# Taking the first two weight tiles after a norm together, in a four-layer transformer kernel

### What does this kernel compute?

```python
mod   = silu(c) @ w_mod[l] + b_mod[l]          # six vectors: shift, scale, gate, twice
a     = rms_norm(h, g1) * (1 + scale1) + shift1
mix   = mixer(a @ w_in, context keys and values from the normed context)
h     = h + gate1 * mix
b     = rms_norm(h, g2) * (1 + scale2) + shift2
h     = h + gate2 * (square(relu(b @ w_ff1)) @ w_ff2)
```

### Which lines change?

- `first_tiles` takes the place of `first_tile`. Two tiles after a norm go together: chunk by chunk for the first four chunks, both tiles; then the other four of tile 0, then those of tile 1. For each chunk the two products with `a_h` come first, behind a wait for `a_h` alone; the product with `a_l` waits for `a_l`. It is used in `b1_in` (one tile in layer 0, two in layer 1), `m_in`, `s_in` and `ff1` of all four layers.
- The first norm of layers 1 and 3 goes in two passes, all latent chunks, then all context chunks. The context pass is made inside the input projection: in `b1_in` two chunks in each of steps 1 to 4, in `s_in` all eight in step 1. Both stand behind the rounding or splitting of the next weight tile.
- `s_in` takes two query tiles first, then keys (the first that needs the context), values and the third query tile.
- In `steps_of` on DVE, step 1 of every phase splits the next weight tile before its `mod_tile`.
- In `ff1` of layer 1 the four keys begin at steps 2, 6, 10, 14 where they began at 0, 4, 8, 12.
- In the opening PE sums the squares before it takes block 2, ACT makes the inverse root ahead of its copy, and tiles 0 and 1 are rounded and split at other chunks of the first norm.

The core of the diff:

```diff
@@ -119,7 +120,8 @@
         nt = cols // P
         base = dict(layer=layer, block=block, l=l, cols=cols)
         phase("aux", **base)
-        phase("norm", final=False, which=0, width=ALL, splits=KC, **base)
+        passes = 2 if l == 1 else 1
+        phase("norm", final=False, which=0, width=ALL, passes=passes, splits=KC * passes, **base)
...
-            phase("s_in", tiles=(2, 4, 2, 2, 2), extra={2: turns(8, 9), 3: turns(0, 1), 4: turns(2, 3)}, **base)
+            phase("s_in", tiles=(2, 2, 2, 4, 2), extra={2: turns(0, 1), 3: turns(8, 9), 4: turns(2, 3)}, **base)
...
         in_ff1, at1, in_ff2, at2 = {
             0: (blocks(0, 10, 12) + blocks(1, 0, 6), range(16), blocks(1, 6, 12) + blocks(2, 0, 2), range(16)),
-            1: (blocks(2, 2, 4), range(0, 16, 4), blocks(2, 4, 6), range(1, 16, 4)),
+            1: (blocks(2, 2, 4), range(2, 16, 4), blocks(2, 4, 6), range(1, 16, 4)),
...
+            def both_parts(form, st, w, j, k):
+
+                n = form.get("n", 256)
+                if form["stays"]:
+                    stat = [form.get("view", view8)(x)[:, k, P * j:P * j + P] for x in w]
+                    mov = [x[:, k, 0:n] for x in (a_h, a_l)]
+                    return (stat[0], mov[0]), (stat[1], mov[0]), (stat[0], mov[1])
+                stat = [x[:, k, P * j:P * j + P] for x in (a_h, a_l)]
+                mov = [view8(x)[:, k, :] for x in w]
+                return (stat[0], mov[0]), (stat[0], mov[1]), (stat[1], mov[0])
+
+            def first_tiles(need, *tiles):
+
+                ws = [tile(st) for st, _ in tiles]
+                outs = [[bank(st["u"] + j)[:, 0:form.get("n", 256)] for j in range(st["units"])] for st, form in tiles]
+
+                def chunk(i, k):
+                    st, form = tiles[i]
+                    kw = dict(skip_group_check=True)
+                    pe.wait_ge(s_xh, need + k + 1)
                     if k == KC // 2:
                         second_half(st)
-                    for j in range(n_units):
-                        if token_major:
-                            mm = product(outs[j][:, 0:256], [x[:, k, P * j:P * j + P] for x in (a_h, a_l)],
-                                         [view8(x)[:, k, :] for x in w], k == 0, k == KC - 1)
-                        else:
-                            mm = product(outs[j][:, 0:n], [view(x)[:, k, P * j:P * j + P] for x in w],
-                                         [x[:, k, 0:n] for x in (a_h, a_l)], k == 0, k == KC - 1)
+                    for j in range(st["units"]):
+                        a, b, _ = both_parts(form, st, ws[i], j, k)
+                        nc.tensor.matmul(outs[i][j], a[0], a[1], start=(k == 0), stop=False, **kw)
+                        nc.tensor.matmul(outs[i][j], b[0], b[1], start=False, stop=False, **kw)
+                    pe.wait_ge(s_xl, need + k + 1)
+                    for j in range(st["units"]):
+                        c = both_parts(form, st, ws[i], j, k)[2]
+                        mm = nc.tensor.matmul(outs[i][j], c[0], c[1], start=False, stop=(k == KC - 1), **kw)
                         if k == KC - 1:
                             mm.then_inc(s_unit, 1)
-                mod_unit(st)
+
+                joint = range(KC // 2) if len(tiles) == 2 else ()
+                for k in joint:
+                    for i in range(2):
+                        chunk(i, k)
+                for i, (st, _) in enumerate(tiles):
+                    for k in range(len(joint), KC):
+                        chunk(i, k)
+                    mod_unit(st)
 
             def row_products(st):
 
...
@@ -847,8 +875,8 @@
                     row_products(b0)
                     mod_unit(b1)
                     turn_rows(b0)
+                    first_squares()
                     row_products(b2)
-                    first_squares()
                     turn_rows(b2)
                     mod_unit(b3, columns=1)
...
                 elif kind == "b1_in":
-                    first_tile(ph["steps"][0], ph["x"] - KC, token_major=True)
-                    for i, st in enumerate(ph["steps"][1:], 1):
+                    steps = ph["steps"]
+                    tok, chans = dict(stays=False), dict(stays=True, n=cols)
+                    if ph["l"] == 0:
+                        first_tiles(ph["x"] - KC, (steps[0], tok))
+                    else:
+                        first_tiles(ph["x"] - 2 * KC, (steps[0], tok), (steps[1], chans))
+                    for i, st in list(enumerate(steps))[1 + ph["l"]:]:
                         w, u = tile(st), st["u"]
+                        if i == 5:
+                            pe.wait_ge(s_xl, ph["x"])
...
                 elif kind == "ff1":
-                    first_tile(ph["steps"][0], ph["x"] - KC)
-                    for st in ph["steps"][1:]:
+                    steps, chans = ph["steps"], dict(stays=True, n=cols)
+                    together = 2 if True else 1
+                    first_tiles(ph["x"] - KC, *((st, chans) for st in steps[:together]))
+                    for st in steps[together:]:
...
-                    first_tile(ph["steps"][0], ph["x"] - KC, False, gate_view)
-                    for i, st in enumerate(ph["steps"][1:], 1):
+                    first_tiles(ph["x"] - KC, (ph["steps"][0], dict(stays=True, n=ALL, view=gate_view)),
+                                (ph["steps"][1], dict(stays=True, n=ALL)))
...
@@ -1139,11 +1177,14 @@
                             mean_square(b // 4 - 1)
                     values(2 * MH - 1)
                 elif kind == "s_in":
-                    first_tile(ph["steps"][0], ph["x"] - KC, width=ALL)
-                    for i, st in enumerate(ph["steps"][1:], 1):
+                    steps, chans = ph["steps"], dict(stays=True, n=LAT)
+                    first_tiles(ph["x"] - 2 * KC, (steps[0], chans), (steps[1], chans))
+                    for i, st in enumerate(steps[2:], 2):
                         w, u = tile(st), st["u"]
-                        for j in range(st["units"]):
-                            if i == 1:
+                        if i == 2:
+                            first_tiles(ph["x"] - KC, (st, dict(stays=True, n=ALL)))
...
+            def rounded_norm(ph, j):
+
+                k, parts = norm_item(ph, j)
+                act.wait_ge(s_nrm, ph["nrm"] + j + 1)
+                for s, c in parts:
+                    ins = nc.scalar.activation(a_h[:, k, c], nrm[:, j % 2, c], ACT.Identity,
+                                               bias=mod[:, ph["layer"] % 2, 24 * ph["which"] + k, s:s + 1])
+                ins.then_inc(s_xh, 1)
...
@@ -1320,36 +1370,39 @@
                     act.wait_ge(s_ctxld, 16)
                     for k in range(KC):
                         nc.scalar.activation(first_sq[:, k, :], h[:, k, :], ACT.Square).then_inc(s_sqf, 1)
+                    act.wait_ge(s_sqm, 1)
+                    inverse_root(rs[:, 0:ALL], PS[:, 4, 0:ALL]).then_inc(s_rstd, 1)
                     copy_rows(1)
+                    round_w(0)
...
+                        if first and k == 5:
+                            round_w(1)
                 elif kind == "b1_in":
                     nt = cols // P
                     for i, st, u in steps_of(ph):
+                        if ph["l"] == 1 and 1 <= i < 5:
+                            for j in range(2):
+                                rounded_norm(plan[plan.index(ph) - 1], KC + 2 * (i - 1) + j)
...
                 elif kind == "s_in":
                     for i, st, u in steps_of(ph):
-                        for j in range(2 if i >= 2 else 0):
-                            copy_unit(u + j, sq_[:, 2 * (i - 2) + j, :], slice(0, LAT), scale=QSCALE)
+                        if i == 1:
+                            for j in range(KC, 2 * KC):
+                                rounded_norm(plan[plan.index(ph) - 1], j)
+                        for j in range(2 if i in (0, 1, 4) else 0):
+                            copy_unit(u + j, sq_[:, 2 * min(i, 2) + j, :], slice(0, LAT), scale=QSCALE)
...
@@ -1723,6 +1779,8 @@
 
             def steps_of(ph):
                 for i, st in enumerate(ph["steps"]):
+                    if i == 1:
+                        split_w(st["s"] + 1)
                     for key, ks in st["parts"]:
                         last = [None, None] if ks[0] == 0 else last
                         mod_tile(key, st, last, ks)
...
+            def context_norm(ph, first, last):
+
+                for j in range(KC + first, KC + last, 2):
+                    scaled(ph, j)
+                    scaled(ph, j + 1)
+                    rest_norm(ph, j)
+                    rest_norm(ph, j + 1)
...
+                            rest_norm(ph, k)
+                        if k + 2 < KC:
+                            scaled(ph, k + 2)
+                        if first and k in (0, 5):
+                            split_w(k // 5)
                 elif kind == "b1_in":
                     for i, st, u in steps_of(ph):
```

(4 more changed lines are left out.)

108 lines of the change are left out of this document (52 added, 56 removed).

### What does the profiler show before the change?

How to read it: one execution, slowest core, us unless ns; L and a number is a source line. 1 busy time by engine, 2 the same in 40 slices (tenths; PEclk the granted TensorE clock), 3 DMA queues, 4 the chain that set the end, 5 groups by cost and what they waited for, 6 DMA issues and landing times.

```text
span 2338.5 us, 31005 instructions
## 1 busy us (share of the span) xinstructions
PE 2212.2 (95%) x12366; PEld 1841.6 (79%) x12366; DVE 1638.2 (70%) x2366; ACT 891.1 (38%) x1351; POOL 674.5 (29%) x439
## 2 busy tenths in 40 slices
PE   5999999999999979999999799988999999999998
PEld 1887668778888768888998586766888888858997
DVE  5665566987768975666779786769876774685443
ACT  2323333232233332344444346752223332374444
POOL 0001110223344620212257302312333456202244
PEclk8999999999999979999999799998999999999999
DMA  9422124446565553345656352214655552713552
GB/s 306 144 91 63 63 74 163 160 144 200 161 215 184 167 167 117 98 128 163 209 201 222 109 181 74 72 37 144 198 177 201 182 189 79 154 37 120 182 182 76
DMA packets 268023, 341.12 MB, mean 146 GB/s; under 512 B 31056, under 2 KB 181464, under 8 KB 267624
## 3 DMA queue, kind: packets, MB, share of 16 engines
q1 hardware_dynamic: 266704, 334.92, 44.8%
q10 hardware_dynamic: 1176, 4.23, 0.6%
HBM read 338.04 MB, written 1.08 MB: 145 GB/s over the span
## 4 chain that ended last, share of the span: by engine, by line
PE 81%; DVE 10%; issue 3%; ACT 2%; POOL 2%; DMA 1%; SPq 0%; ACTq 0%; POOLq 0%; DVEq 0%
PE PS L691 24%; PE PS L692 23%; PE PS L693 23%; DVE bias L1687 4%; DVE w_l L1657 3%; PE PS L901 2%; PE PS L924 2%; PE PS L775 1%; PE PS L1077 1%; PE PS L911 1%; DVE work L1842 1%; POOL a_l L2230 1%; PE PS L1103 1%; DMA ring<-in_w_mod 1%; DVE a_l L1856 1%
## 5 line engine op out<-in xcount | busy, mean ns | idle before, releaser
L691 PE MATMUL PS<-a_h,w_h 128*128 128x512 f32 (+1 forms) x2808 | 972.5, 346 | 41.4 <-DVE a_l L1856 27.0
L692 PE MATMUL PS<-a_l,w_h 128*128 128x512 f32 (+1 forms) x2808 | 959.0, 342 | 0.0
L693 PE MATMUL PS<-a_h,w_l 128*128 128x512 f32 (+1 forms) x2808 | 958.4, 341 | 0.0
L1657 DVE TENSOR_TENSOR w_l<-ring,w_h 128x1024 fp32r<-128x1024 f32 (+1 forms) x416 | 578.7, 1432 | 197.1 <-ACT w_h L1273 195.4
L691 PEld LDWEIGHTS PS<-a_h,w_h 128*128 128x128 f32 x2808 | 537.4, 191 | 138.6 <-issue 62.5
L1273 ACT ACTIVATE w_h<-ring 128x1024 fp32r<-128x1024 f32 (+1 forms) x416 | 408.7, 1032 | 511.4 <-PE PS L693 510.6
L693 PEld LDWEIGHTS PS<-a_h,w_l 128*128 128x128 f32 x2808 | 537.2, 191 | 60.1
L692 PEld LDWEIGHTS PS<-a_l,w_h 128*128 128x128 f32 x2808 | 537.7, 191 | 56.2
L1687 DVE SCALAR_TENSOR_TENSOR bias<-ring,silu,bias 128x512 f32<-128x512 f32 x518 | 438.6, 899 | 4.1 <-DMA ring<-in_w_mod 0.5
L2230 POOL TENSOR_TENSOR a_l<-hid,a_h 128x2048 fp32r<-128x2048 f32 (+1 forms) x60 | 228.7, 3811 | 229.1 <-ACT a_h L1297 229.1
L2245 POOL TENSOR_TENSOR hid<-hid 128x256 f32<-128x256 f32 (+1 forms) x128 | 157.5, 1231 | 415.3 <-ACT hid L1255 415.3
(11 more groups left out here) (198 smaller groups left out, 2307.2 us busy)
## 6 DMA issues: line engine op xcount, KB each, us to landing
ring<-in_w_ff SPq DMA_DIRECT2D x64, 1024.0 KB, 6.1
ring<-in_ffn_w SPq DMA_DIRECT2D x64, 1024.0 KB, 5.5
ring<-in_w_mod SPq DMA_DIRECT2D x48, 1024.0 KB, 5.1
ring<-in_ada_w SPq DMA_DIRECT2D x48, 1024.0 KB, 5.1
ring<-in_w_in SPq DMA_DIRECT2D x42, 1024.0 KB, 5.3
ring<-in_mlstm_w_in SPq DMA_DIRECT2D x12, 1024.0 KB, 5.9
ring<-in_w_o SPq DMA_DIRECT2D x8, 1024.0 KB, 5.2
ring<-in_w_attn_out SPq DMA_DIRECT2D x4, 1024.0 KB, 5.6
```

Source lines behind the costliest of these rows:

```text
L691: nc.tensor.matmul(out, stat[0], mov[0], start=start, stop=False, **kw)
L692: nc.tensor.matmul(out, stat[0], mov[1], start=False, stop=False, **kw)
L693: return nc.tensor.matmul(out, stat[1], mov[0], start=False, stop=stop, **kw)
L1657: V.tensor_tensor(w_l[:, n % 2, c], ring[:, split_raw[n] % SLOTS, c], w_h[:, n % 2, c].bitcast(F32), ALU.subtract).then_inc(s_wl, 1)
```

### How long did it take before?

| | us |
|---|---|
| median of 3 runs | 2340.42 |
| lowest, highest | 2339.36, 2341.02 |
| the profiled execution | 2340.36 |
| its span | 2338.5 |
| PE busy | 2212.2 |
| DVE busy | 1638.2 |
| ACT busy | 891.1 |
| POOL busy | 674.5 |

### What did the forecast say?

PE was taken as the bound, busy 2212.2 us of a 2338.5 us span, with DVE's fixed queue deciding whether earlier starts count. The terms summed to a loss of 9.9 us on 2340.4, so 2350 us, range 2338 to 2359.

### Faster or slower?

Run time stayed within half a per cent, up by 0.26%.

The changed kernel took 2344.7 us (median of 20 runs, 2341.53 to 2349.1), the kernel before 2339.39 us beside it (20 runs). The ratio is 1.0026, with a 95% interval of 1.0019 to 1.0032: slower, by 5.3 us between the medians and by some 6 by the ratio. The forecast was 2350, with a range of 2338 to 2359. The profiled executions differ by 4.0 us in span (2342.5 and 2338.5), so a sum over their stages has to give 4.0, not 5.3 or 6.

A forecast was written before the change was run, and what follows sets the result against it.

The forecast's parts named there:

- the rival in which ff2 of layer 1 loses nothing: Layer 1's ff2: POOL's chain was already the bound, so no loss there; 2345.4 us, chance 0.13.
- Start of a norm: All stages: PE waits for chunk 0's `a_h`, not `a_l`; wait 0.95 us shorter, low clock still costs 2.0.
- Wide ff1: Layers 0 and 2: tile 0 ends later, the split delays key 1, PE waits at `mod_unit`; -6.1 us each.
- ff2 of layer 1: Moved keys push the last modulation sums into ff2, delaying its splits and PE; -5 us, bounds -1 and -7.
- all other swaps at step 1: Remaining phases: splitting before the modulation work lies under PE's work; 0, or up to 2.3 us a split if uncovered.
- Opening: Squares ahead of block 2 start the first norm 3.7 us earlier, tile 0 ends at 64.1; +5.6 us, bounds +4 and +7.
- Input projection, layer 1: Earlier start is eaten by context pairs between splits, with 3.8 us of idle before tile 5; 0, bounds -2 and +2.5.
- Input projection, layer 2: Tile 1 ends 7 us earlier, 3 kept, less 1 for the clock; +2 us, bounds 0 and +3.5.
- Input projection, layer 3: PE stands 2.7 us for the first context chunk, against a 1.75 us earlier start; -0.9, bounds -3 and +1.5.
- Rival 1: Both wide ff1: DVE ends key 1 in time, no stalls, +1 us each; 2336 us, chance 0.10.
- The other rivals: Context passes fully hidden in layers 1 and 3: 2338 us, chance 0.10; all stalls at upper bounds: 2357 us, chance 0.15.
- The clock behind the wait: Wide ff1: the new wait of some 5 us at `mod_unit` brings the low clock, costing 2.0 us.

The follow-up runs named there:

- e3: Kernel before, with only the split of the next weight tile moved ahead of the modulation work at step 1: 2344.63 us, ratio 1.0037.
- e4: Changed kernel, with the four keys of layer 1's ff1 back at steps 0, 4, 8, 12: 2345.79 us, ratio 1.0034 to the kernel before.
- e11: e7 with the four keys of layer 1's ff1 back at steps 0, 4, 8, 12: 2326.36 us, ratio 0.9951 to the kernel before.
- e6: Changed kernel, without the split ahead of the modulation work at step 1 in layer 1's ff2: 2342.26 us, ratio 1.0022 to the kernel before.
- e7: Changed kernel, without the split ahead of modulation work at step 1 in both wide ff1 and layer 1's ff2: 2323.02 us, ratio 0.9933.
- e9: e7 with the old opening (squares behind block 2, first two splits at their old places): 2333.24 us, ratio 0.9978 to the kernel before.
- e12: The same kernel as e7, run again as the base of its group: 2324.97 us, ratio 0.9944 to the kernel before.
- e1: Changed kernel, with no split ahead of the modulation work at step 1 anywhere; two tiles together stay: 2329.11 us, ratio 0.9962.
- e5: Changed kernel, without the split ahead of the modulation work at step 1 in the two wide ff1: 2329.51 us, ratio 0.9962.

### Why the prediction came out as it did

Sign and range were right, the size (10 us slower, against 4 to 6) was not. That the time fell into the range owes something to luck: the two wide ff1 lost 3.5 us more than the forecast, and most other stretches together came out some 9 us better than theirs. The measured 2344.7 also lies near the 2345.4 of the rival in which ff2 of layer 1 loses nothing, but that rival's condition did not hold: the stretch lost 3.7 us. By its steps:

- **Start of a norm.** Foretold 0.95 us earlier, measured 0.92 (4.36 to 3.44). Right. The low clock behind it cost 2.0 us before (0.50 for 4 us) and 1.5 in the changed kernel's layer 0 (0.63 in the 4 us from 462.80).
- **Wide ff1.** The mechanism was right in each link: tile 0's end later, DVE idle until 482.65, key 1 behind the split, a wait at `mod_unit` that had not been there. It was sized low: 6.1 for 8.0 and 7.7. Tile 0's copies came 4.3 us later, counted from the norm's start (forecast 4.8), the wait was 6.23 us (4.5 to 5.5), `mod_unit` 4.8 us later in layer 0 and 5.3 in layer 2 (4.1). The mis-sized term is key 1, taken as half of the 12.4 us for both, 6.1. The trace of before already had them unequal: key 0 ran from 482.49 to 487.34, key 1 from 487.44 to 495.00. In the changed kernel they took 4.86 and 6.95 us. In this execution 1.2 us of layer 0's loss come 300 us behind, in the clock, so that 6.8 and 7.7 are the mechanism's. What the text left out was that the swap alone, without the pair, already makes PE wait (2.41 and 1.37 us in e3).
- **ff2 of layer 1.** Forecast -5, measured -3.7 in the stretch, for the wrong reason, so that its nearness is luck. The step that failed is "the sums come first": the moved keys cost some 0.7 us in ff2 (e4), and with what they give in ff1 they gain 2.5 to 2.7 us in the stretch (e4, e11). The cause is the swap (e3, e6, e7). With the split ahead of them both halves of the key stand between two splits (1210.05 to 1220.79), where before a split stood between the halves. The prediction had "all other swaps at step 1" at 0 and did not price this one apart. (The -6.7 that the prediction names beside this term is 3.8 and 2.9, without the clock; -5 and 2.9 would be -7.9.)
- **Opening.** Forecast +5.6, by e9 6.2 to 6.9. The mis-sized term is block 2: the forecast's norm start of 44.4 puts its end near 40, and it ended at 37.9 in the changed kernel, since its weights were there when PE came. The norm began at 42.10 and tile 0's copies at 61.59, not 64.1 (69.76 before). In the profile of the changed kernel 8.4 us show at the second modulation unit. That is 1.5 more than e12 against e9, and the clock during the squares makes most of the difference (last section).
- **Input projection, layer 1.** Forecast 0, measured +2.5. The wait ahead of tile 5 came as foretold (3.48 for 3.8, below). The mis-sized terms are its end and what it costs: tile 5 began 38.6 us behind the norm's start, where before it took 42.4 and the forecast had it 2.3 earlier, and the clock behind the wait was 0.63 for 4 us, 1.5 us lost for 2.3. The clock that came back 8 us sooner in the first tiles releases DVE's splits sooner and so fits the earlier end; that link is argued, not tested.
- **Input projection, layer 2.** Forecast +2, measured +3.0. Right in size, but the swap gives it, not the pair as the forecast had it: e3 has it all, and e1, with the pair alone, has none.
- **Input projection, layer 3.** Forecast -0.9, measured +2.1 in this execution, +0.6 in e5 and e7. PE's wait for the first context chunk was there, 2.12 for 2.7; the 1.5 us above that are the clock again.

```profile
889.48 0.77 PE L699 MATMUL PS<-a_h,w_h 128*128 128x512 f32 x1 [3.48 <-DVE a_l L1840]
...
2013.57 0.47 PE L749 MATMUL PS<-a_h,w_h 128*128 128x512 f32 x1 [2.12 <-ACT a_h L1346]
```

- **Rival 1** (no stalls in wide ff1) did not come true, but e5 and e7 are that case made by hand: 2329.5 us with layer 1's loss left in. It had been worked out as 2336.
- **The other rivals.** The context passes were not fully hidden (waits of 3.48 and 2.12 us), and not all stalls reached their upper bounds.
- **The clock behind the wait.** It stood at 0.50 or 0.51 from 492.44, where PE started again, to 496.5, so 2.0 us were lost there, the 2.0 of the forecast. By the 1.67 us a stall that the Trainium skill's page "TensorE: Matmul & The Clock Gate", section "HAM oscillation — how this bites in real kernels", tells of one kernel, the estimate would have been 0.8; the rows speak against that size here, not against a stall bringing the low clock.
- **DVE beside POOL.** Key 0, with POOL idle, takes 4.86 us, key 1 6.95, with 2.49 us of POOL's squares beside it (486.70). Of these 2.1 us, 0.5 are key 0's own: it begins with two cheaper instructions (L1741, 0.48 us each, where the L1743 take 0.74). The other 1.6 are two instructions of key 1 that began at 486.77 and 488.21, beside POOL's, and took 1.53 and 1.52 us; the other six took 0.74. That fits the Trainium skill's page "SBUF — State Buffer", section "Who interferes with whom", by which a DVE instruction with two inputs from that memory contends with a GpSimd instruction that reads it.

### What carries over to other kernels?

In a queue that issues in a fixed order, an instruction that waits holds up all behind it: move a waiting one forward only where what it waits for is done by then, and where it isn't, price the work queued behind it. Two edits that both delay one engine should be priced each alone and then together: the swap alone was free in my sum, and cost 5.8 us by the medians when it was run alone. And an edit applied to every phase by one line should be looked at phase by phase: the same swap gained 1 to 3.3 us in one stage and lost in three.
